# Chunks of the normalised rows, high and low parts, 1048 bytes apart instead of 1024

## The diff under test

Each of the two buffers gets 6 more elements (24 bytes) a chunk, and the kernel uses a view that leaves them out. A chunk starts 1048 bytes behind the one before it; each buffer takes 8384 bytes of a partition instead of 8192, and what is declared behind the two lies 384 bytes further on. No instruction is added or taken away.

```diff
-        h_hi, h_lo = sb("h_hi", [C, T], F32R), sb("h_lo", [C, T], F32R)
+        h_hi, h_lo = (sb(n, [C, T + 6], F32R)[:, :, 0:T] for n in ("h_hi", "h_lo"))
         xm_hi, xm_lo = sb("xm_hi", [C, T + 2], F32R), sb("xm_lo", [C, T + 2], F32R)
```

## The program it belongs to

```python
for l in range(DEPTH):
    mod = cond @ w_ada[l] + b_ada[l]
    (sh1, sc1, g1, sh2, sc2, g2, sh3, sc3, g3) = jnp.split(mod, N_MOD, axis=-1)
    h = modulate(rms_norm(x, norm_g[l, 0]), sh1, sc1)
    x = x + 0.5 * g1[:, None, :] * swiglu(h, w_ff_in[l, 0], w_ff_out[l, 0])   # 1024 -> 2*2816 -> 1024
    h = modulate(rms_norm(x, norm_g[l, 1]), sh2, sc2)
    x = x + g2[:, None, :] * token_mix(h, ...)      # h @ w_in (6416 wide), h @ w_gate (3072), branches, w_out
    h = modulate(rms_norm(x, norm_g[l, 2]), sh3, sc3)
    x = x + 0.5 * g3[:, None, :] * swiglu(h, w_ff_in[l, 1], w_ff_out[l, 1])
```

## Baseline

| | before |
|---|---|
| time, median of 3 (lowest to highest) | 1568.42 us (1568.14 to 1570.75) |
| span of the profiled execution | 1569.6 us |
| TensorE matmul busy | 1548.2 us, 99%, 12591 instructions |
| TensorE weight loads busy | 1505.5 us, 96% |
| VectorE busy | 1133.6 us, 72% |
| ScalarE busy | 801.0 us, 51% |
| DMA, queue of the weights | 63.0% of 16 engines |
| chain that ended last | PE 86%, DVE 9%, ACT 2% |

### Profiler output for the unedited kernel

How to read it: one execution, slowest core, us unless ns; L and a number is a source line. 1 busy time by engine, 2 the same in 40 slices (tenths; PEclk the granted TensorE clock), 3 DMA queues, 4 the chain that set the end, 5 groups by cost and what they waited for, 6 DMA issues and landing times.

```text
span 1569.6 us, 29266 instructions
## 1 busy us (share of the span) xinstructions
PE 1548.2 (99%) x12591; PEld 1505.5 (96%) x12591; DVE 1133.6 (72%) x1533; ACT 801.0 (51%) x970; POOL 25.2 (2%) x29
## 2 busy tenths in 40 slices
PE   7999999999999999999999999999999999999998
PEld 6999999999999999999999999999999899999998
DVE  4597777898556988775877768769855588977444
ACT  2444336888446346433464333677855544453342
POOL 0000000000100000000000000000001000000000
PEclk9899999999999999999999999999999999999999
DMA  9879855554456885778558785554454589675451
GB/s 319 305 240 278 281 165 165 150 161 136 141 162 213 301 301 205 264 258 286 201 200 280 259 291 166 147 163 149 140 156 146 171 313 314 225 254 189 162 194 49
DMA packets 284001, 333.52 MB, mean 212 GB/s; under 512 B 13084, under 2 KB 235200, under 8 KB 283872
## 3 DMA queue, kind: packets, MB, share of 16 engines
q1 hardware_dynamic: 276112, 327.40, 63.0%
q10 hardware_dynamic: 7760, 4.26, 1.1%
HBM read 330.23 MB, written 1.38 MB: 211 GB/s over the span
## 4 chain that ended last, share of the span: by engine, by line
PE 86%; DVE 9%; ACT 2%; issue 1%; DMA 0%; SPq 0%; DVEq 0%; ACTq 0%
PE ps L490 73%; DVE w_lo L1438 3%; PE ps L837 3%; DVE scratch L1335 1%; PE ps L552 1%; ACT w_hi L964 1%; PE ps L752 1%; DVE hf L1482 1%; DVE h_lo L1487 1%; PE ps L620 1%; PE ps L553 1%; PE ps L698 1%; DVE xT L1502 1%; PE ps L799 1%; PE ps L514 1%
## 5 line engine op out<-in xcount | busy, mean ns | idle before, releaser
L490 PE MATMUL ps<-h_hi,w_hi 128*128 128x256 f32 x2336 | 666.1, 285 | 0.6 <-DVE w_lo L1438 0.6
L490 PE MATMUL ps<-h_lo,w_hi 128*128 128x256 f32 x2336 | 660.7, 283 | 0.0
L490 PE MATMUL ps<-h_hi,w_lo 128*128 128x256 f32 x2336 | 660.7, 283 | 0.0
L1438 DVE TENSOR_TENSOR w_lo<-raw,w_hi 128x2048 fp32r<-128x2048 f32 x237 | 541.4, 2286 | 124.9 <-ACT w_hi L964 124.9
L964 ACT ACTIVATE w_hi<-raw 128x2048 fp32r<-128x2048 f32 x237 | 452.1, 1910 | 207.0 <-PE ps L490 202.7
L490 PEld LDWEIGHTS ps<-h_hi,w_hi 128*128 128x128 f32 x2336 | 447.7, 192 | 8.7 <-issue 7.1
L490 PEld LDWEIGHTS ps<-h_lo,w_hi 128*128 128x128 f32 x2336 | 447.9, 192 | 0.5 <-issue 0.5
L490 PEld LDWEIGHTS ps<-h_hi,w_lo 128*128 128x128 f32 x2336 | 447.9, 192 | 0.0
L490 PE MATMUL ps<-xm_hi,w_hi 128*128 128x256 f32 x704 | 198.2, 282 | 0.0
L490 PE MATMUL ps<-xm_hi,w_lo 128*128 128x256 f32 x704 | 197.5, 281 | 0.0
L490 PE MATMUL ps<-xm_lo,w_hi 128*128 128x256 f32 x704 | 197.3, 280 | 0.0
(11 more groups left out here) (269 smaller groups left out, 1816.2 us busy)
## 6 DMA issues: line engine op xcount, KB each, us to landing
raw<-in_w_ff_in_dram SPq DMA_DIRECT2D x176, 512.0 KB, 4.7
eyr<-in_w_ada_dram SPq DMA_DIRECT2D x144, 512.0 KB, 6.9
raw<-in_w_in_dram SPq DMA_DIRECT2D x100, 512.0 KB, 4.7
raw<-in_w_ff_out_dram SPq DMA_DIRECT2D x88, 512.0 KB, 4.6
raw<-in_w_gate_dram SPq DMA_DIRECT2D x48, 512.0 KB, 4.6
raw<-in_w_branch_dram SPq DMA_DIRECT2D x48, 512.0 KB, 4.5
raw<-in_w_out_dram SPq DMA_DIRECT2D x16, 512.0 KB, 5.5
rgw<-in_rg_w_dram ACTq DMA_DIRECT2D x16, 128.0 KB, 2.2
```

The lines of the kernel that those rows point to most:

```text
L490: last = mm(outs, a, b[:, cc, :], start=clear and cc == 0 and q == 0, stop=cc == n - 1 and q == 2, skip_group_check=True)
L1438: tt(w_lo[:, p % SPLIT, :], raw[:, p % RAW, :], w_hi[:, p % SPLIT, :].bitcast(F32), ALU.subtract).then_inc(lo_ready, 1)
```

## A guess before measuring

The prediction took TensorE to bound the kernel almost everywhere. A gain of 1.0 ns on each of 7008 matmuls on h, 7.0 us, taken from 1568.4 us gave 1561.4 us, range 1555 to 1568.

## Measured

Change in run time: -0.2%.

| | before | after |
|---|---|---|
| time, median of 9 (lowest to highest) | 1568.42 us (1568.10 to 1571.97) | 1567.19 us (1564.63 to 1568.24) |
| ratio to before, 95% interval | | 0.998 (0.9971 to 0.999) |
| span of the profiled execution | 1569.6 us | 1566.5 us |
| TensorE matmul busy | 1548.2 us | 1544.1 us |
| TensorE weight loads busy | 1505.5 us | 1501.0 us |

What follows compares the result with a forecast made beforehand.

Steps and rivals of the forecast that it cites:

- TensorE bounds the kernel, and only the cost of one matmul counts: Whole kernel: TensorE is busy 99% of the span, so what one matmul costs counts; 7008 matmuls stream h_hi or h_lo.
- The term for h, 1.0 ns on 7008 matmuls, 7.0 us: Matmuls on h: running as xm does in the branches, 118.9 ns instead of 119.9, they save 7.0 us, all on the path.
- the distance of 8192 bytes between the two parts of h: Suggested difference between operands: h_hi and h_lo lie exactly 8192 bytes apart, xm_hi and xm_lo 8256; the change makes h's 8384.
- the sum left all matmuls but those on h at their old pace: Forecast sum: only the 7008 matmuls on h changed pace, 7.0 us; no term for the 3264 on xm and hid.
- The rival, that the pace follows absolute placement: Buffers behind h move 384 bytes; if h gained nothing, xm and hid lose 3.3 us, 1571.7 us; slower by over 0.2%: 0.08.

## Looking back

### Why the prediction was half right

The forecast was 1561.4 us, a gain of 7.0 us. The kernel took 1567.19 us, inside the range of 1555 to 1568 but with less than half of the gain: ratio 0.998, about 3.1 us.

**TensorE bounds the kernel, and only the cost of one matmul counts: right.** The other engines' busy times did not move (VectorE 1133.6 and 1133.1 us), and the saving of the kernel is that of its stream of matmuls (from the first on a weight slab to the last: 1515.5 us before, 1511.7 after), less a start 0.7 us later.

**The term for h, 1.0 ns on 7008 matmuls, 7.0 us: right in size, for another reason than the one suggested.** The trace shows 119.88 ns from start to start before and 118.95 after, 6.5 us on the main line and 7.2 us with the other uses of h. The prediction suggested the distance of 8192 bytes between the two parts of h. With that distance and the chunks of 1024 bytes kept and both parts moved by 128 bytes, h still ran at 118.8 ns in place of 119.9. What held h back was its place: all its chunks and all blocks of weights started at multiples of 512 bytes, and then the matmuls keep a fixed pace, exactly 120 ns in 6514 of 6943 distances. The pad helped because it also moved all chunks of h but the first of h_hi off that place; that was luck.

**The failed step: the sum left all matmuls but those on h at their old pace.** The prediction named the displacement of the buffers behind h by 384 bytes only as a rival, in the case that h gained nothing. In the changed kernel h gained and the others lost: hid, which the displacement put at a multiple of 512 bytes, went from 118.89 to 119.83 ns (+1.07 us), xm from 118.35 to 119.08 (+1.5 us), and the xm products of 258 columns gave back 0.2. These 2.8 us are the main cause of the small gain; waits and the rest took 0.6 more. So 7.2 - 3.4 = 3.8 us are left in the stream of matmuls, of which 3.1 show in the span, since the stream began 0.7 us later.

Two things slow these buffers, and they do not add up. The first is the displacement: with 384 unused bytes behind an h that was left as it was, the stream took 3.0 us more and the kernel was 3.5 us slower (ratio 1.0022). The second comes with h itself: when h leaves its fixed pace, the feed-forward matmuls on xm slow down with no displacement modulo 512 bytes. With the padding kept and xm and hid put back at their places modulo 512 bytes (512 bytes behind the old ones), hid ran at 118.7 ns again, but those 960 matmuls took 119.95 ns in place of 117.9 before and 118.6 in the changed kernel, and the stream was only 0.3 us shorter than with the change. Without the displacement, then, the gain would have been nearly as small; a term for the displacement alone would not have mended the sum.

**The rival, that the pace follows absolute placement: its cost was about right, its rule wrong.** It priced xm and hid falling to the pace of h at 3.3 us; displacing them alone cost 3.0 us in the stream, with hid at 119.9 ns and xm at 119.3. (At 1.0 ns for each of the 3264 matmuls it priced the 960 feed-forward ones on xm too low: they ran at 117.9 ns, 2.0 below h.) But with the weights moved by the same 128 bytes as h the ratio was 0.9999 and h ran at 119.88 ns. What decides is the start relative to the weights, not the absolute one; a move of xm and hid by 512 bytes left both at their pace to 0.1 ns.

The Trainium skill, "TensorE: Matmul & The Clock Gate", section "Step-by-step: what each phase is for", says that TensorE has two independent read ports into SBUF and that loading the next weights takes no read bandwidth from the running matmul. The runs neither confirm nor refute it. They show that the pace of the matmuls depends on where the moving operand lies relative to the weights, 119.9 against 118.8 ns, and that moving both together brings back 119.9. A small conflict between the two reads would fit this and would go against the section, but that mechanism is argued here and not shown.

Open: why 960 matmuls on xm are slower behind an h that is off its fixed pace, while those on hid, behind the same h, are not. Their distances repeat at each position of the 48 to within a standard deviation of 0.4 ns over the products of before, and in another pattern with h off its pace (113 to 124 ns), so it looks like a phase carried over from the stretch ahead. No run isolates that.

### What to carry to other kernels

When TensorE streams without gaps and every matmul costs the same to the nanosecond (here 120 ns, with 192 ns for each weight load), look at where the moving operand starts relative to the weights; here taking h off a multiple of 512 bytes made its matmuls faster by 0.8 to 0.9%. A pad inside one buffer moves every buffer behind it: list the places of all matmul operands before and after, and put a term for each into the sum. Even that can miss a part, since here one group slowed down without a change of its place modulo 512 bytes; measure the pace of each group afterwards. The placement can be changed without padding: with h moved by 128 bytes and the buffers behind it by 512, the stream was 5.6 us shorter, against 3.8 us with the change.

### What the runs showed of the hardware

- The fixed pace. With moving operand and weights at the same place modulo 512 bytes, for all chunks and both parts, start-to-start distances settle at 120 ns within about nine matmuls (6514 of 6943 on h before). At other places they vary between 112 and 130 ns around a mean of 117.9 to 119.95 ns, at 256 columns. The Trainium skill, "TensorE: Matmul & The Clock Gate", section "Back-to-back issue gap", states a distance of N/2.4 + 2.5 ns for an isolated matmul of N columns; from that, 109 ns for 256 columns is an estimate. The streams of this kernel, each matmul with its own weight load, were all slower than that.
- The pace of a group of matmuls can depend on more than its own place. xm in the feed-forward parts ran at 117.9 ns behind an h at its fixed pace and at 119.5 to 119.95 ns behind an h off it, at the same place modulo 512 bytes. hid in the same parts (118.7 to 118.9 ns) and xm in the branches (118.8 ns) showed no such change.
